# The decay matrices of a gated delta rule: the column term as a bias of the exponentials, the row term as products of 512 columns, and the step in slot 22 instead of slot 1

## The chip, the cores and the metric

One Trainium2 chip, all 8 cores, one launch. The work is split over the cores beforehand, each core runs the same program on its own data, and no core waits for another. The time is that of the slowest core, in microseconds (us) of the device, as the median of several executions.

## What is computed

One layer of a decoder with three parallel head groups (a convolution module, a gated delta rule, cross-attention into a memory), between an input projection and an output projection with a layer norm. The change is in the delta rule. Of the reference, what matters here is this:

```
q, k, v = split(silu(causal_dwconv(qkv)))            # 8 heads of 128
gcum  = cumsum(g)                                     # per head, within a chunk of 64 tokens
decay = exp(where(i >= j, gcum[i] - gcum[j], -inf))   # 64 x 64 per head and chunk
m     = where(i > j, (beta k) k^T * decay, 0)
tinv  = inverse(eye + m)
a_qk  = q k^T * decay
u = tinv-terms of (beta v) - tinv-terms of (beta k exp(gcum)) @ S      # chunk after chunk
o = (q exp(gcum)) @ S + a_qk @ u
S = S * exp(gcum_last) + (k exp(gcum_last - gcum))^T @ u
```

The kernel treats two chunks together, as a tile of 128 tokens, and keeps the transposed matrix: partition = the earlier token (column term, minus gcum), free axis = the later token (row term, plus gcum). Masked places get minus 30000 before the exponential.

## The kernel before

**Heads as stages.** A prompt sequence is shared by two cores, and the delta rule on a core is 16 prompt "heads" n = 0 to 15 of 8 tiles each (0 to 7 are the 8 heads over the first half of the sequence, 8 to 15 the same heads over the core's own half) and n = 16, the sample tokens of all 8 heads. For each n the kernel projects q, k and v (for n of 8 and more also the gate, and at n = 16 the convolution gate), forms the 8 decay tiles and the triangular inverse, and then walks the 8 tiles, because the state of one tile is needed by the next.

**Blocks and slots.** One loop over `b` (-2 to 17) and `j` (0 to 23) is written out for each engine; (b, j) is slot j of block b. Nothing is scheduled at run time: each engine runs its instructions in this order and waits on semaphores. In block b the projection of head b + 2 is issued in 24 equal parts, the "a step" of head b + 1 (`a_step`, table `A_AT`) does one of its parts N, D, T, G, Aq, Qt, L0 to L5, W, X in fixed slots, and the walk (`hop`) does the tiles of heads b and b - 1 in two lanes. `prev(b, j, d)` lets an engine do in slot j what belongs to the slot d earlier: ScalarE follows TensorE by one slot in most things, VectorE by one or two.

**The walk.** A tile of a lane has three hops r = 0, 1, 2. With r = 0 TensorE multiplies keys (L662) and, for own tokens, queries (L664) by the state `Sb`, and VectorE forms the residual (L1098). With r = 1 TensorE applies the inverse (L677, L678), and ScalarE scales into `ubf` (L934). With r = 2 TensorE forms the update (L683, L687), VectorE adds it to the state `Sf` (L1107), and ScalarE casts `Sf` to `Sb` (L947), for which the next r = 0 of that lane waits. In slots 22 and 23 of a block both lanes have r = 2, in slots 0 and 1 of the next r = 0. The first tile of a head below 8 has no L662.

**The decay step D.** TensorE writes 8 tiles of 128 x 128 into PSUM banks 5 and 6: the mask with 4 tiles in one product (L766), then for each tile one product that adds the row term (L772, `ones` against three bf16 parts of gcum) and one that adds the column term (L773, the same parts against minus ones). ScalarE then takes the exponential of both banks in one instruction (L977) into `decT`. GpSimd makes the masked and scaled `decC` of it (L1321, L1324), VectorE multiplies with `decC` (P0, L1153) and `decT` (L1166). TensorE's T step in slot 3 overwrites banks 5 and 6 with transposes (L783, L784) and waits for the exponential; VectorE scales them (L1080).

**Tables of ScalarE.** Silu (L910 for gates, L961 and L966 after the short convolutions) and Exp (L977) stand in different tables. An `ACT_TABLE_LOAD` is put ahead of the first instruction that needs another one. Copies, squares and Tanh need none in this trace.

**GpSimd and SyncE** issue the DMAs: the weights of the projection (L210), and the rows of gcum (`rows`), which SyncE moves from transposed layout into place before heads 0 and 8, and for the samples after the D step of head 8.

Of the kernel before, what the change touches and what calls it, by code (L numbers as in the profile page):

```python
# [53 lines left out]
def build_nc():  # L54
# [99 lines left out]
    with ExitStack() as es:  # L154
        def sem(name):
            return es.enter_context(nc.semaphore(name))
# [144 lines left out]
        trsS = sb(dl2, [8, 3, 128], BF)  # L301
# [83 lines left out]
        for n in range(17):  # L385
            own_ = n >= 8
            for tab, parts in ((A_PE, ["N", "D", "T", "G"] + ["Aq"] * own_ + ["Qt", "P1", "Q1"]
                                + [x + str(k + (x != "Y")) for k in range(1, 6) for x in "PQY" if (x == "Y") or (x == "P" and k < 4) or (x == "Q" and k < 5)] + ["W", "X1", "X"]),
                               (A_DVE, ["c", "T", "P0"] + ["aq"] * own_ + ["Y%d" % k for k in range(1, 6)]),
                               (A_ACT, ["D", "Q0", "P1", "Q1", "P2", "Q2", "P3", "Q3", "P4", "Q4", "Q5", "W", "X1", "Xc", "X"]),  # L390
                               (A_POOL, ["n", "decC", "Y0"])):
                for x in parts:
                    tab[n, x] = len(tab) + 1

        A_AT = {0: "N", 1: "D", 3: "T", 6: "G", 8: "Aq", 9: "Qt", 11: "L0", 12: "L1", 13: "L2", 14: "L3", 15: "L4", 16: "L5", 18: "W", 20: "X"}

        def a_step(b, j):
            n = b + 1
            if 0 <= n <= 16 and j in A_AT and not (n < 8 and A_AT[j] == "Aq"):
                return n, A_AT[j]  # L400
            return None, None
# [128 lines left out]
        wbd = part([128, 16, 16], BF)  # L530
        s_wbd, s_bd, s_bds = sem("s_wbd"), sem("s_bd"), sem("s_bds")
# [15 lines left out]
        with nc.Block() as block:  # L547
# [63 lines left out]
            def _(e):  # L611
# [39 lines left out]
                for b in range(-2, 18):  # L651
                    for j in range(24):
# [100 lines left out]
                        elif what == "D":  # L753
# [11 lines left out]
                            for half_ in range(2):  # L765
                                e.matmul(out=psb[5 + half_][:], lhsT=ident_b, rhs=neg.unsqueeze(1).broadcast_to([128, 4, 128]), start=True, stop=False)  # L766
                                for t in range(4 * half_, 4 * half_ + 4):
                                    h = n % 8
                                    p = 0 if n == 16 else 32 * (h % 4)
                                    row = rowsS[0:3, t, :] if n == 16 else rows[p:p + 3, h // 4, t, :]  # L770
                                    bk = psb[5 + half_][:, 128 * (t % 4):128 * (t % 4) + 128]
                                    e.matmul(out=bk, lhsT=ones_b[p:p + 3, :], rhs=row, start=False, stop=False)  # L772
                                    ins = e.matmul(out=bk, lhsT=row, rhs=nones_b[p:p + 3, :], start=False, stop=t % 4 == 3)  # L773
# [88 lines left out]
            def _(e):  # L862
# [3 lines left out]
                def decays(f, i):  # L866
# [19 lines left out]
                    else:  # L886
                        e.wait_ge(s_gt, f + 1)
                        ins = e.copy(out=trs[:, 3 * f:3 * f + 3, :], in_=v3(by.bitcast(BF)[0:64, 0:384]))
                        if f == 1:
                            ins = e.copy(out=trsS[:], in_=v3(by.bitcast(BF)[0:8, 384:768]))  # L890
                        ins.then_inc(s_trs, 1)

                for b in range(-2, 18):
                    for j in range(24):
# [40 lines left out]
                        if r == 1 and n >= 8:  # L935
                            L, h = n % 2, n % 8
                            if L and ot_no(n, t) == 1:
                                e.wait_ge(s_ctap, 4)
                            if pair_no(n, t // 2) > 1:
                                e.wait_ge(s_on[L], pair_no(n, t // 2) - 1)  # L940
                                e.wait_ge(s_so[L], ot_no(n, t) - 1 - t % 2)
# [29 lines left out]
                        if what == "D":  # L971
# [5 lines left out]
                            e.activation(out=decT[:].rearrange("p t n -> p (t n)"), in_=ps[:, 512 * 5:512 * 7], func=AF.Exp).then_inc(s_aS, 1)  # L977
# [45 lines left out]
            def _(e):  # L1023
# [3 lines left out]
                def decays(f, i):  # L1027
# [46 lines left out]
                    else:  # L1074
                        e.wait_ge(s_stA, f + 1)
# [199 lines left out]
            def _(e):  # L1275
# [14 lines left out]
                for b in range(-2, 18):  # L1290
                    for j in range(24):
# [25 lines left out]
                        if what == "D":  # L1317
# [860 lines left out]
```

## Time and profile before

| | |
|---|---|
| median of 3 runs | 1328.01 us (1327.37 to 1331.43) |
| profiled execution, its own time | 1329.01 us |
| its span on the slowest core (core 0) | 1327.5 us; cores 1309.5 to 1327.5 |
| TensorE / VectorE / ScalarE / GpSimd busy | 80% / 64% / 45% / 44% of the span |
| heads stage (first decay step to last hop) | about 74 to 998 us |

The rows come from the slowest core. Times are counted from the first instruction. In a timeline row "[1.89 <-ACT t L947]" says that the engine was idle 1.89 us before the instruction, and what it waited for last. Matmuls are pipelined: how long one takes is read from start to start, not from its own duration.

### The profile page before, as it was taken

What the parts mean: (1) busy time and instruction counts of PE and PEld (TensorE: products, weight loads), DVE (VectorE), ACT (ScalarE), POOL (GpSimd) and SP (SyncE); (2) the same over time, 40 slices, a digit from 0 to 9 for tenths busy, and PEclk for the clock granted to TensorE, in tenths of its full rate; (3) what the DMA queues carried; (4) which work ended last, traced back from release to release, by engine and by line L of the source; (5) the groups of instructions that cost most, each with busy time, mean ns of one, the idle gap of its engine ahead of it and who ended that gap; (6) DMA issues with size and microseconds to landing.
All of it is one profiled execution on the core that took longest, in us unless ns stands there. A gap on an engine that the chain in (4) does not pass through costs nothing. (4 is left out here: it accounts for less than half of the span.)

```text
span 1327.5 us, 33096 instructions; the slowest of 8 cores (1309.5 to 1327.5 us)
## 1 busy us (share of the span) xinstructions
PE 1058.8 (80%) x11234; PEld 632.6 (48%) x11252; DVE 844.0 (64%) x1593; ACT 598.0 (45%) x1420; POOL 580.8 (44%) x629
## 2 busy tenths in 40 slices
PE   1777998878778788888888899889756877599994
PEld 0445554545454454555555555556543445244442
DVE  0244458788766888767687887765441455457776
ACT  0344555444443443454555555555441555323433
POOL 2032157878788686413144242342311002246753
PEclk9787999989989798999999999899978889699998
DMA  9981131140403322222222222322547658868863
GB/s 141 157 143 18 29 56 18 20 73 17 74 3 55 54 38 35 52 38 35 49 39 40 46 43 52 67 38 50 99 83 120 122 94 162 188 222 239 244 212 115
DMA packets 56067, 112.18 MB, mean 85 GB/s; under 512 B 21072, under 2 KB 35792, under 8 KB 53072
## 3 DMA queue, kind: packets, MB, share of 16 engines
q0 software_dynamic: 23712, 66.79, 30.5%
q1 hardware_dynamic: 32192, 43.28, 11.3%
q8 instruction: 95, 1.56, 0.5%
q14 instruction: 68, 0.56, 0.1%
HBM read 156.38 MB, written 21.07 MB: 134 GB/s over the span
## 5 line engine op out<-in xcount | busy, mean ns | idle before, releaser
L715 PE MATMUL ps<-t 128*128 128x345 bf16 (+3 forms) x2496 | 489.7, 340 | 55.9 <-DMA t<-xp 32.8
L715 PEld LDWEIGHTS ps<-t 128*128 128x128 bf16 x2496 | 232.3, 102 | 198.3 <-issue 62.4
L1198 DVE SCALAR_TENSOR_TENSOR t<-ps,t 128x342 f32<-128x342 f32 (+1 forms) x360 | 204.5, 569 | 101.1 <-ACT t L929 85.5
L1249 DVE SCALAR_TENSOR_TENSOR t<-t 128x1024 f32<-128x1024 f32 x120 | 162.4, 1353 | 4.9
L210 POOL DMA_DIRECT2D t<-w_blk x76 | 45.4, 598 | 236.7 <-PE ps L715 161.3
L1660 PE MATMUL ps<-t 128*128 128x512 bf16 x558 | 130.3, 386 | 5.9 <-DVE t L1845 4.3
L1356 POOL TENSOR_TENSOR t<-t 128x342 bf16<-128x342 bf16 (+1 forms) x72 | 65.4, 908 | 156.5 <-ACT t L961 155.0
L1375 POOL TENSOR_SCALAR t<-t 128x128 f32<-128x128 f32 x120 | 99.3, 828 | 14.2 <-POOL t L1377 11.7
L1178 DVE TENSOR_TENSOR t<-ps,t 128x512 bf16<-128x512 f32 x85 | 58.6, 690 | 71.8 <-PE ps L831 70.5
L929 ACT ACTIVATE t<-ps,t 128x342 f32<-128x342 f32 (+1 forms) x120 | 65.8, 549 | 84.5 <-PE ps L715 83.9
L947 ACT CAST t<-t 128x128 bf16<-128x128 f32 x128 | 38.3, 299 | 138.5 <-DVE t L1107 109.5
L1660 PEld LDWEIGHTS ps<-t 128*128 128x128 bf16 x576 | 54.5, 99 | 70.0 <-issue 8.9
L733 PE MATMUL ps<-t 128*128 128x394 bf16 x384 | 83.4, 338 | 4.0 <-ACT t L1008 2.2
L961 ACT ACTIVATE t<-t 128x342 bf16<-128x342 f32 (+1 forms) x120 | 58.8, 490 | 61.0 <-DVE t L1198 60.6
L1377 POOL TENSOR_TENSOR t<-t 128x128 f32<-128x128 f32 x120 | 75.5, 629 | 17.8
L228 PE MATMUL ps<-t 128*128 128x384 bf16 x384 | 72.4, 346 | 5.4 <-PEq L547 5.4
L662 PE MATMUL ps<-t 128*128 128x128 bf16 x120 | 27.5, 229 | 58.2 <-ACT t L947 57.2
L1080 DVE TENSOR_TENSOR t<-ps,t 128x1024 bf16<-128x1024 bf16 x34 | 41.4, 1217 | 33.6 <-PE ps L784 15.0
L1107 DVE SCALAR_TENSOR_TENSOR t<-t,ps 128x128 f32<-128x128 f32 x120 | 40.3, 340 | 33.5 <-PE ps L687 27.6
L1389 POOL TENSOR_TENSOR t<-t 128x2 f32<-128x2 f32 x32 | 22.4, 701 | 79.6 <-DVE t L1257 79.6
L228 PEld LDWEIGHTS ps<-t 128*128 128x128 bf16 x384 | 39.3, 103 | 37.5 <-issue 16.5
L1339 POOL TENSOR_TENSOR t<-t 64x512 bf16<-64x512 bf16 x34 | 43.4, 1276 | 26.5 <-DVE t L1153 23.7
(254 smaller groups left out, 2026.8 us busy)
## 6 DMA issues: line engine op xcount, KB each, us to landing
t<-w_blk POOLq DMA_DIRECT2D x76, 512.0 KB, 5.3
t<-xres SPq DMA_DIRECT2D x18, 512.0 KB, 5.2
t<-sdelta SPq DMA_DIRECT2D x16, 512.0 KB, 7.1
odelta_s<-t SPq DMA_DIRECT2D x16, 512.0 KB, 4.9
y<-t SPq DMA_DIRECT2D x8, 1024.0 KB, 4.6
t<-w_out POOLq DMA_DIRECT2D x3, 2048.0 KB, 28.0
t<-xo POOLq DMA_DIRECT2D x2, 2364.0 KB, 66.6
t<-ck POOLq DMA_DIRECT2D x4, 1024.0 KB, 9.8
```

The costliest lines, as they stand in the source:

```text
L228: ins = e.matmul(out=psb[bank][:, 0:n], lhsT=wt(w)[:, k, :], rhs=xO[:, k, c0:c0 + n], start=k == 0, stop=k == 15)
L715: ins = e.matmul(out=psb[ci % 2][:, 0:n_], lhsT=wt(w)[:, k, :], rhs=m[:, k, c0:c0 + n_], start=k == 0, stop=k == 15)
L733: ins = e.matmul(out=psb[4][:, 0:w], lhsT=wt(("C", c, x))[:, k, :], rhs=xO[:, k, c0:c0 + w], start=k == 0, stop=k == 15)
L929: e.activation(out=acc[CONVN[c] % 2][:, 0:w], in_=bk[:, 3:3 + w], func=AF.Copy, scale=pv[:, PV_QW + 4 * fc + 3:PV_QW + 4 * fc + 4]).then_i ...
L961: e.activation(out=dst[:, 342 * jj:342 * jj + w], in_=acc[CONVN[c] % 2][:, 0:w], func=AF.Silu).then_inc(s_sil, 1)
L1178: e.tensor_tensor(out=Yn[:].rearrange("p t n -> p (t n)"), in0=psb[7], in1=Yb[(k - 1) % 2][:].rearrange("p t n -> p (t n)"), op=ALU.add).t ...
L1198: ins = e.scalar_tensor_tensor(out=av[:, 0:w], in0=bk[:, q:q + w], scalar=pv[:, PV_QW + 4 * fc + q:PV_QW + 4 * fc + q + 1], in1=av[:, 0:w] ...
L1249: o.inc(e.scalar_tensor_tensor(out=hv, in0=src, scalar=cw, in1=hv, op0=ALU.mult, op1=ALU.add))
L1356: e.tensor_tensor(out=dst[:, a0:a0 + w], in0=q[:, a0:a0 + w], in1=q[:, a0:a0 + w], op=ALU.mult).then_inc(s_sqr, 1)
L1375: o.inc(e.tensor_scalar(out=utap[:], in0=usamp[:, :, q:q + 8], scalar1=cw, scalar2=None, op0=ALU.mult))
L1377: ins = e.tensor_tensor(out=hs, in0=hs, in1=utap[:], op=ALU.add)
L1660: ins = e.matmul(out=psb[OB[u]][:], lhsT=mixT[:, k, 128 * ti:128 * ti + 128], rhs=wo[k // 4][:, k % 4, 512 * nb:512 * nb + 512], start=k = ...
```

## The change

The products with the column term are gone. Instead ScalarE takes 8 exponentials of 128 columns, one per tile, each with minus gcum as its bias of one value per partition; `ngc` holds these, made by one small VectorE instruction in each of the two decay preparations. The row terms of four tiles are one product of 512 columns. The D step of head n (2 to 16, and 1) stands in slot 22 of block n - 2, one block earlier than its N, and no longer in slot 1 of block n - 1; head 0 keeps its place. GpSimd's `decC` hangs on N's turn, one slot earlier than before. The sample rows of gcum are staged in `osb[0]`, and ScalarE waits for their DMA before it first writes there.

```diff
-        trsS = sb(dl2, [8, 3, 128], BF)
+        trsS = osb[0][0:8, :, :].rearrange("p x n -> p (x n)")[:, 0:192].bitcast(BF).rearrange("p (r n) -> p r n", n=128)
...
-        A_AT = {0: "N", 1: "D", 3: "T", 6: "G", ...
+        A_AT = {0: "N", 3: "T", 6: "G", ...
         def a_step(b, j):
             n = b + 1
+            if (b, j) == (-1, 1):
+                return 0, "D"
+            if j == 22 and 1 <= n + 1 <= 16:
+                return n + 1, "D"
...
+        ngc = sb(dl2, [128, NT, 8])
...
                             for half_ in range(2):
+                                h, ts = n % 8, slice(4 * half_, 4 * half_ + 4)
+                                p = 0 if n == 16 else 32 * (h % 4)
+                                four = rowsS[0:3, ts, :] if n == 16 else rows[p:p + 3, h // 4, ts, :]
                                 e.matmul(out=psb[5 + half_][:], lhsT=ident_b, rhs=neg..., start=True, stop=False)
-                                for t in range(4 * half_, 4 * half_ + 4):
-                                    ...
-                                    e.matmul(out=bk, lhsT=ones_b[p:p + 3, :], rhs=row, start=False, stop=False)
-                                    ins = e.matmul(out=bk, lhsT=row, rhs=nones_b[p:p + 3, :], start=False, stop=t % 4 == 3)
+                                ins = e.matmul(out=psb[5 + half_][:], lhsT=ones_b[p:p + 3, :], rhs=four, start=False, stop=True)
...
+                            if not L and ot_no(n, t) == 1:
+                                e.wait_ge(s_rows2, 16 * 27)
...
-                            e.activation(out=decT[:]..., in_=ps[:, 512 * 5:512 * 7], func=AF.Exp).then_inc(s_aS, 1)
+                            if n % 8 == 0:
+                                e.wait_ge(s_stD, min(n // 8 + 1, 2))
+                            for t in range(8):
+                                ins = e.activation(out=decT[:, t, :], in_=ps[:, 2560 + 128 * t:2688 + 128 * t], func=AF.Exp, bias=tok(ngc, n)[:, t:t + 1])
+                            ins.then_inc(s_aS, 1)
...
+                        e.tensor_scalar(out=ngc[:, r, :], in0=gc_[:, r, :], scalar1=-1.0, scalar2=None, op0=ALU.mult)
...
-                        if what == "D":
+                        if what == "N":
                             e.wait_ge(s_aS, A_ACT[n, "D"])
```

TensorE from slot 23 of block 8 into slot 2 of block 9, before. L683 is the update of slot 23, L662 and L664 the keys and queries of slots 0 and 1, L748 and L751 the N step of head 10, L766 to L773 its D step (L772 and L773 alternate eight times in all), L677 slot 2.

```order
L683 MATMUL ps<-t 128x128 [waits s_bub1]
L715 MATMUL ps<-t 128x384 x8
L662 MATMUL ps<-t 128x128 [waits s_bsb0,s_oos0]
L664 MATMUL ps<-t 128x128
L715 MATMUL ps<-t 128x345 [waits s_w0,s_ptap]
L715 MATMUL ps<-t 128x345 x7
L748 MATMUL ps<-t 128x1 [waits s_psqr,s_aACT]
L748 MATMUL ps<-t 128x1 x7
L751 MATMUL ps<-t 128x1 x8
L662 MATMUL ps<-t 128x128 [waits s_bsb1]
L664 MATMUL ps<-t 128x128
L715 MATMUL ps<-t 128x345 x8
```

The changed kernel there (L774 and L775 are the D step, L688 is what was L683, L667 and L669 what were L662 and L664, L720 what was L715, L753 and L756 the N step):

```order
L774 MATMUL ps<-t 128x512 [waits s_aACT]
L775 MATMUL ps<-t 128x512
L774 MATMUL ps<-t 128x512
L775 MATMUL ps<-t 128x512
L688 MATMUL ps<-t 128x128 [waits s_bub1]
L720 MATMUL ps<-t 128x384 x8
L667 MATMUL ps<-t 128x128 [waits s_bsb0,s_oos0]
L669 MATMUL ps<-t 128x128
L720 MATMUL ps<-t 128x345 [waits s_w0,s_ptap]
L720 MATMUL ps<-t 128x345 x7
L753 MATMUL ps<-t 128x1 [waits s_psqr,s_aACT]
L667 MATMUL ps<-t 128x128 [waits s_bsb1]
```

The D step of four products now stands ahead of slot 23's update, and nothing of it is left between slot 1 and slot 2, where the 18 products stood behind the last row of the first piece.

ScalarE at the same place, before. L910 is Silu on a gate, L947 the cast of the state (semaphore 0 for one lane, 1 for the other), L966 a Silu, L1020 a square, L929 the start of a short convolution, L977 the exponential.

```order
L934 ACTIVATE t<-ps,t 128x128 [waits s_bum1]
L947 CAST t<-t 128x128 [waits s_bsf0]
L910 ACTIVATE t<-ps 128x384 [waits s_pj]
L947 CAST t<-t 128x128 [waits s_bsf1]
L966 ACTIVATE t<-t 128x128 [waits s_pcvS]
L1020 ACTIVATE t<-t 128x128 [waits s_oos0,s_oon0,s_oso0]
L929 ACTIVATE t<-ps,t 128x342 [waits s_pj,s_psil]
L977 ACTIVATE t<-ps 128x1024 [waits s_aPE,s_aPOOL,s_aDVE]
L934 ACTIVATE t<-ps,t 128x128 [waits s_bum0]
```

And in the changed kernel (L984 are the exponentials, L936, L951, L912, L970, L1028, L931 what were L934, L947, L910, L966, L1020, L929):

```order
L936 ACTIVATE t<-ps,t 128x128 [waits s_bum1]
L951 CAST t<-t 128x128 [waits s_bsf0]
L984 ACTIVATE t<-ps,t 128x128 [waits s_aPE,s_aPOOL,s_aDVE]
L984 ACTIVATE t<-ps,t 128x128 x7
L912 ACTIVATE t<-ps 128x384 [waits s_pj]
L951 CAST t<-t 128x128 [waits s_bsf1]
L970 ACTIVATE t<-t 128x128 [waits s_pcvS]
L1028 ACTIVATE t<-t 128x128 [waits s_oos0,s_oon0,s_oso0]
L931 ACTIVATE t<-ps,t 128x342 [waits s_pj,s_psil]
L936 ACTIVATE t<-ps,t 128x128 [waits s_bum0]
```

The exponentials moved ahead of a Silu on a gate and of the cast of the second lane. They stand so for heads 9 to 16 (for head 8 too, but there the second lane starts a head that needs no keys times state); for heads 2 to 7 the row between exponentials and cast is a start of a short convolution, not a Silu.

## Rows read from the trace of the kernel before

**Rows 1.** The page's busy times: engine, us (share) xinstructions.

```profile
PE 1058.8 (80%) x11234; PEld 632.6 (48%) x11252; DVE 844.0 (64%) x1593; ACT 598.0 (45%) x1420; POOL 580.8 (44%) x629
```

**Rows 2.** Windows: the heads stage (us, five engines busy, then clock, DMA share, GB/s).

```profile
74.00:998.00 924.00, 767.23 (x9195) 480.78 (x9192) 644.37 (x1248) 455.16 (x1165) 448.65 (x514) 0.93 0.27 48
```

**Rows 3.** Waits of TensorE, 70 to 940 us: waiting, released by, total, times, longest.

```profile
PE ps L662 <- ACT t L947: 50.8, 37, 7.8
PE ps L783 <- ACT t L977: 0.9, 2, 0.5
```

**Rows 4.** Timeline of TensorE, slot 23 to slot 2 around head 10's D.

```profile
598.29 0.22 PE L683 MATMUL ps<-t 128*128 128x128 bf16 x1
601.34 0.22 PE L662 MATMUL ps<-t 128*128 128x128 bf16 x1
602.63 0.38 PE L766 MATMUL ps<-t 128*128 128x512 bf16 x1
602.94 0.22 PE L772 MATMUL ps<-t 3*128 3x128 bf16 x1
604.15 0.21 PE L772 MATMUL ps<-t 3*128 3x128 bf16 x1
604.21 0.21 PE L773 MATMUL ps<-t 3*128 3x128 bf16 x1
604.36 0.24 PE L677 MATMUL ps<-t 64*64 64x128 bf16 x1
604.70 1.35 PE L715 MATMUL ps<-t 128*128 128x345 bf16 x8
614.00 0.22 PE L662 MATMUL ps<-t 128*128 128x128 bf16 x1 [1.89 <-ACT t L947]
615.32 2.18 PE L715 MATMUL ps<-t 128*128 128x345 bf16 x8 [1.05 <-DVE t L1198]
```

**Rows 5.** Timeline of ScalarE there, to 613.5 us.

```profile
599.90 0.49 ACT L910 ACTIVATE t<-ps 128x384 bf16<-128x384 f32 x1 [1.83 <-PE ps L715]
600.29 0.29 ACT L947 CAST t<-t 128x128 bf16<-128x128 f32 x1
...
604.62 1.28 ACT L977 ACT_TABLE_LOAD   x1 [1.12 <-PE ps L773]
605.91 1.02 ACT L977 ACTIVATE t<-ps 128x1024 f32<-128x1024 f32 x1
...
608.28 0.36 ACT L934 ACTIVATE t<-ps,t 128x128 bf16<-128x128 f32 x1
608.53 0.37 ACT L942 ACTIVATE t<-ps,t 128x128 f32<-128x128 f32 x1
608.92 1.28 ACT L961 ACT_TABLE_LOAD   x1
...
613.45 0.30 ACT L947 CAST t<-t 128x128 bf16<-128x128 f32 x1 [2.74 <-DVE t L1107]
```

**Rows 6.** The update and the keys of rows 4 for head 16.

```profile
931.67 0.22 PE L683 MATMUL ps<-t 128*128 128x128 bf16 x1
...
934.27 0.22 PE L662 MATMUL ps<-t 128*128 128x128 bf16 x1
```

**Rows 7.** The same for head 5.

```profile
304.29 0.22 PE L683 MATMUL ps<-t 128*128 128x128 bf16 x1
306.89 0.22 PE L662 MATMUL ps<-t 128*128 128x128 bf16 x1
```

**Rows 8.** A run of 512-column products on TensorE, output projection.

```profile
1161.35 3.40 PE L1660 MATMUL ps<-t 128*128 128x512 bf16 x15 [0.16 <-issue]
```

**Rows 9.** Windows behind two waits of TensorE, columns as in rows 2.

```profile
615.70:619.00 3.30, 3.30 (x20) 2.20 (x19) 2.10 (x6) 1.27 (x6) 0.75 (x1) 0.50 0.48 97
898.00:905.00 7.00, 7.00 (x57) 4.33 (x56) 5.58 (x10) 2.51 (x10) 2.80 (x4) 1.00 0.43 75
```

**Rows 10.** VectorE when it scales head 10's transposes.

```profile
608.89 1.23 DVE L1080 TENSOR_TENSOR t<-ps,t 128x1024 bf16<-128x1024 bf16 x1 [2.26 <-PE ps L687]
```

More of the change, by code:

```diff
@@ L386, in build_nc @@
             own_ = n >= 8
-            for tab, parts in ((A_PE, ["N", "D", "T", "G"] + ["Aq"] * own_ + ["Qt", "P1", "Q1"]
+            for tab, parts in ((A_PE, (["D", "N"] if n else ["N", "D"]) + ["T", "G"] + ["Aq"] * own_ + ["Qt", "P1", "Q1"]
                                 + [x + str(k + (x != "Y")) for k in range(1, 6) for x in "PQY" if (x == "Y") or (x == "P" and k < 4) or (x == "Q" and k < 5)] + ["W", "X1", "X"]),
@@ L393, in build_nc @@
                     tab[n, x] = len(tab) + 1
-        A_AT = {0: "N", 1: "D", 3: "T", 6: "G", 8: "Aq", 9: "Qt", 11: "L0", 12: "L1", 13: "L2", 14: "L3", 15: "L4", 16: "L5", 18: "W", 20: "X"}
+        A_AT = {0: "N", 3: "T", 6: "G", 8: "Aq", 9: "Qt", 11: "L0", 12: "L1", 13: "L2", 14: "L3", 15: "L4", 16: "L5", 18: "W", 20: "X"}
         def a_step(b, j):
             n = b + 1
+            if (b, j) == (-1, 1):
+                return 0, "D"
+            if j == 22 and 1 <= n + 1 <= 16:
+                return n + 1, "D"
             if 0 <= n <= 16 and j in A_AT and not (n < 8 and A_AT[j] == "Aq"):
@@ L765, in _ @@
                             for half_ in range(2):
+                                h, ts = n % 8, slice(4 * half_, 4 * half_ + 4)
+                                p = 0 if n == 16 else 32 * (h % 4)
+                                four = rowsS[0:3, ts, :] if n == 16 else rows[p:p + 3, h // 4, ts, :]
                                 e.matmul(out=psb[5 + half_][:], lhsT=ident_b, rhs=neg.unsqueeze(1).broadcast_to([128, 4, 128]), start=True, stop=False)
-                                for t in range(4 * half_, 4 * half_ + 4):
[L768 to L771, printed above, removed]
-                                    e.matmul(out=bk, lhsT=ones_b[p:p + 3, :], rhs=row, start=False, stop=False)
-                                    ins = e.matmul(out=bk, lhsT=row, rhs=nones_b[p:p + 3, :], start=False, stop=t % 4 == 3)
+                                ins = e.matmul(out=psb[5 + half_][:], lhsT=ones_b[p:p + 3, :], rhs=four, start=False, stop=True)
                             ins.then_inc(s_aPE, 1)
@@ L889, in decays @@
                         if f == 1:
-                            ins = e.copy(out=trsS[:], in_=v3(by.bitcast(BF)[0:8, 384:768]))
+                            ins = e.copy(out=trsS, in_=v3(by.bitcast(BF)[0:8, 384:768]))
                         ins.then_inc(s_trs, 1)
@@ L976, in _ @@
                                     e.wait_ge(s_aD, A_DVE[n - 1, "aq"])
-                            e.activation(out=decT[:].rearrange("p t n -> p (t n)"), in_=ps[:, 512 * 5:512 * 7], func=AF.Exp).then_inc(s_aS, 1)
+                            if n % 8 == 0:
[3 more added lines that the diff above has]
+                            ins.then_inc(s_aS, 1)
                         elif what == "Qt":
```

## The prediction

> **What bounds the kernel now.** I read the page's busy times first, then the stretches, the waits, and last the timelines of TensorE and ScalarE around one D step. TensorE is busy 80% of the span, every other engine 64% or less [rows 1]. The heads stage is 924 of the 1327.5 us, with TensorE busy 767 us of it; what is behind it begins when the last hop is done, so a delay in the heads stage is paid in full. The stretch is in [rows 2]. TensorE runs its written order without a break except where a hop or a convolution holds it up. The largest of these waits is that of the keys times state (L662) for the cast of the state on ScalarE (L947), 50.8 us in 37 waits, while the wait for the exponential itself, at the transposes, is 0.9 us in all [rows 3]. So there are two prices: work taken off TensorE counts nearly in full where it is the one that runs, and work on ScalarE counts only where a hop waits for the cast behind it.
>
> In the timeline the reader is to see how tight a hop is. Head 10's D begins at 602.63 and the next product starts at 604.36: 1.73 us [rows 4]. All eight D steps of heads 9 to 16 take 1.72 or 1.73 us. From slot 23's update (L683, 598.29) to slot 1's keys times state (L662, 601.34) TensorE needs 3.05 us, without a wait [rows 4]. In that time ScalarE does Silu on a gate (599.90) and the cast (600.29), each as soon as its input is there [rows 5].
>
> **What TensorE saves.** The D step loses 8 row products and 8 column products and gets two of 512 columns and three rows. The trace has no such product. Below, its price is that of a plain 512-column one, 3.40 us for 15 with the last one's tail, 0.216 from start to start [rows 8]; four of these make 0.87. Above, each change between 128 and 3 rows costs: from L766 to L772 it is 0.31 and not 0.216, from the last L773 to L677 it is 0.15 and not the 0.06 from L772 to L773 [rows 4]. That is 0.1 for each of four changes, and 1.26 us for the step. I take 1.26, since those rows are the same change of rows at the same place; the saving is 0.47 us a head (0.86 at best). For heads 9 to 16, where TensorE is the engine that runs at this place, 8 x 0.47 = **-3.8 us** (-6.9 at best).
>
> **What ScalarE does instead, and who stands behind it.** Moving D puts the exponentials ahead of slot 0's Silu and of slot 0's cast, which the second lane needs in slot 1. I count from T0, the start of slot 23's update, which directly follows D:
>
> - From the start of the product after D to the table load: 604.62 - 604.36 = 0.26, and 0.02 more for a last product that is longer, 0.28.
> - Load to exponential, 605.91 - 604.62 = 1.29.
> - Eight exponentials of 128 columns. The nearest rows are ScalarE instructions of 128 columns out of PSUM with one value per partition (L934, L942): 0.25 from start to start, the last 0.37. Together 7 x 0.25 + 0.36 = 2.11, against 1.02 for the one of 1024.
> - Silu on a gate needs its table back: 0.02 from the end of the instruction before (608.53 + 0.37, load at 608.92), and 1.29 as above. Before, this load stood in slot 4, ahead of L961, with no cast close behind.
> - Silu to cast, start to start, 0.39; the cast 0.30; from its end to L662, 614.00 - 613.75 = 0.25.
>
> All from [rows 4, 5]. The sum is 5.93 us. TensorE would be there after 3.05, so **it waits 2.9 us in slot 1**. The same interval is 3.05 for head 9 as for head 10, 3.10 to 3.24 for the five heads behind them and 2.60 for head 16 [rows 6]: 24.5 in all. 8 x 5.93 - 24.5 = **+23.0 us**. Bounds: with exponentials of 0.13 each (1.02 divided by 8, no cost per instruction) it is 5.0 a head, +15.5; with 0.36 each and no overlap it is 6.8, +30.
>
> A rule speaks against the load's price. The Trainium skill, "ScalarE: Activation LUTs", section "What ACT_TABLE_LOAD costs", gives 2.66 us for a switch, 1.28 for the load and 1.38 for a drain. This trace disagrees: from load to the instruction 1.29, and 0.02 between the instruction before and the load. By the page the sum would have 2.7 us more a head.
>
> **Heads 1 to 8.** For odd heads below 8 (3, 5, 7) the cast is needed in slot 1 too, but what stands between is L929, no Silu: 0.28 + 1.29 + 8 x 0.25 + 0.44 + 0.30 + 0.25 = 4.56. TensorE's interval is 2.60 at head 5 [rows 7], and read in the same way 3.36 at head 7 and 2.79 at head 3: waits of 2.0, 1.2 and 1.8. For even heads a new head starts in slot 1 without L662, and no cast is late; only at head 8 the projection of slot 2 wants its bank from the late Silu, about 1.2. Sum +6.2 at worst; at best nothing of it and 8 x 0.47 saved, -3.8. In this part VectorE, with the long convolution, holds TensorE up again and again, and gets time back in such a wait. I take **+1**.
>
> **The clock.** A wait of this length has a second price. Of the 12 waits of 2.2 us and more between 160 and 950 us, 11 have a stretch at half clock (0.50, the level of 1.2 GHz) that begins in or right behind them; only the one that ends at 897.00 has none. The windows show such a stretch at 615.7, there behind two waits of 1.89 and 1.05 together, and the full clock behind 897 [rows 4, 9]. At half clock 8 products of 345 columns take 2.18 and not 1.35 us [rows 4], and a stretch of 3.3 us in which TensorE is busy throughout [rows 9] does half its work: 1.7 us lost. Slots 1 and 2 are such work, in which TensorE waits for nobody. 8 x 1.7 x 11/12 = **+12 us**, between 0 and 13.6.
>
> **What is free.** One slot earlier for `decC` on GpSimd, and the T step that no longer waits for the exponential: 0.9 us at most [rows 3]. That D leaves slot 1 brings T nearer to slot 1; VectorE has 2.26 us idle ahead of L1080 [rows 10] and takes that in. The two `ngc` instructions of 64 and 72 elements are a fraction of a microsecond, once. The wait for the sample rows stands in block 8, and their DMA is issued after head 8's D in block 6, two blocks earlier. SyncE's queue gets the rows of heads 8 on three slots sooner, none later. I take 0 for these; without their cover the largest would cost 1 us.
>
> **Sum.** +23.0 - 3.8 + 1 + 12 = +32 us. On the profiled execution's own 1329.0 that is 1361; the median of the runs is 1 us lower: **1360 us**.
>
> **The rivals.**
> *Waits, no clock.* The clock stays up behind the new waits, as it did behind the one at 897 [rows 9]: 1329 + 20 - 1 = 1348. Against it stand the 11 of 12.
> *Half taken back.* VectorE uses the waits for the taps of the long convolution (L1249), and the later waits of TensorE, 1.89 and 1.05 in head 10's block [rows 4], become shorter. Half of 23 and little of the clock: +10 to +15, 1340. Against it: these waits begin with L1080, which is held up by TensorE's transposes and not by a backlog, as VectorE's idle 2.26 us show [rows 10].
> *Faster.* The same mechanism to the full: every later wait in the block shrinks by what slot 1 waits, because the tap and the scaling behind the transposes are what the next L662 waits for (VectorE from 608.89 on [rows 10], the cast at 613.45 [rows 5]), and D saves its 0.47 in 17 heads: 1328 - 8 = 1320. It decides from the point where more than 2.4 of the 2.9 us come back in each block. The later waits of a block are long enough for it, but their place in the order speaks against it.
> *Dearer switches.* A switch also empties the engine, and costs the 1.29 of its load once more where short instructions stand around it: 2 x 1.29 in 8 heads, 1360 + 21 = 1381. The 0.02 ahead of the load at 608.92 speaks against it [rows 5]. The page named above states such a drain.
> *No saving.* If the three-row product is slow, so that D stays at 1.7 us, the forecast is 4 us higher, within the range.
>
> **How the numbers follow.** Forecast with waits and clock, 1350 to 1370: 0.58. Waits without clock, 1343 to 1350: 0.15. Half taken back, 1333 to 1343: 0.11. Dearer switches or worse, above 1370: 0.04. Faster, around 1320: 0.09. No difference: 0.03. Something within 0.3% (4 us) of 1328 is about what a measurement of this kernel cannot tell from no change. So faster 0.09, same 0.03, slower 0.88. A range from 1337 to 1370 leaves out the faster cases, no difference, the dearer switches and a part of the half-way case: about 0.2. The forecast alone is 1350 to 1370.
>
> **What would show it.** In the changed profile: a D step of 1.2 us (L774 to L688); two table loads a head as before, the second now ahead of L912; eight L984 of 0.25 from start to start; waits of L667 for L951 of 2.5 to 3.3 us in slot 1 of heads 9 to 16, where there were none, and of 1 to 2 us at heads 3, 5 and 7; half-clock stretches behind most of the long ones; the waits in slots 6 and 12 as before. If L667 starts in slot 1 without a wait, or VectorE's idle time ahead of its scaling is gone and the waits behind it too, the forecast is wrong.

## The result, and the profile after

The changed kernel took 1377.8 and 1378.7 us in the two executions that no die-wide fall of the clock disturbed (median of all four 1389.7; before: 1327.9). The ratio is 1.037, with a 95% interval of 1.033 to 1.040: about **+50 us** where +32 were forecast. The time lies above the range.

The page of after: busy times of the engines.

```profile
PE 1068.6 (78%) x10996; PEld 625.4 (45%) x11014; DVE 845.9 (61%) x1595; ACT 619.3 (45%) x1541; POOL 576.4 (42%) x629
```

Against [rows 1], ScalarE's busy time has grown the most, by 21 us. TensorE executes some 240 instructions fewer and is yet busy 10 us longer; the mean granted clock of the slowest core is 0.910, and was 0.923.

The profile places the loss when the time is cut at the N steps of head 8 and of head 16. Both windows begin at 69.40, where head 0's N step starts in the changed kernel; before, it started at 67.84, so 1.6 us of the first difference arose ahead of it. Windows of before and of after (us; busy times of TensorE, its weight loads, VectorE, ScalarE, GpSimd; clock, DMA share, GB/s):

```profile
69.40:482.80 413.40, 335.25 (x4097) 208.62 (x4098) 281.63 (x478) 188.86 (x396) 266.54 (x315) 0.91 0.28 45
482.80:933.70 450.90, 394.06 (x4519) 244.41 (x4517) 334.75 (x696) 238.96 (x681) 165.41 (x179) 0.97 0.25 45
```

```profile
69.40:502.20 432.80, 346.16 (x4003) 207.37 (x4001) 284.14 (x481) 201.49 (x458) 264.58 (x317) 0.88 0.27 44
502.20:979.80 477.60, 397.54 (x4407) 239.94 (x4406) 334.48 (x694) 246.85 (x736) 163.07 (x177) 0.96 0.24 42
```

From such windows, cut to 1 us each, the difference divides into three. Idle is the window less TensorE's busy time; "clock" is busy time times (1 - granted clock); "work" is what is left.

| | heads 0 to 8 | heads 8 to 16 | both |
|---|---|---|---|
| forecast | +1 | +31 | +32 |
| measured | **+19.4** | +26.7 | +46.1 |
| of it idle | +8.5 | +23.2 (forecast +23.0) | +31.7 |
| clock | **+12.9** | +5.9 (forecast +12) | +18.8 |
| work | -2.0 | -2.4 (forecast -3.8) | -4.4 |

Behind head 16's N step another 2.6 us are lost, and 48.7 is the difference of the spans (1376.2 and 1327.5). The last of the eight forecast waits, that of head 16, lies behind its N step too (3.40 us, at 983.83): the second stretch holds seven of them, 19.0 us, and 0.98 us for head 8's bank. That its idle time comes to +23.2 against a forecast of +23.0 for all eight is in part chance.

The table compares two single cores, core 0 before and core 6 after. The mean of all eight cores, each from its own N step to its own, says more:

| mean of 8 cores | start to head 0 | heads 0 to 8 | heads 8 to 16 | behind |
|---|---|---|---|---|
| before | 68.3 | 413.1 | 448.7 | 389.4 |
| changed | +0.9 | **+18.4** | +28.3 | +3.1 |
| of it idle | | +9.9 | +20.8 | |
| clock | | +11.8 | +10.7 | |
| work | | -3.2 | -3.3 | |

The 28.3 and 3.1 us together are 31.4, where the prediction had 31 for heads 9 to 16. What is missing lies in the early heads.

**The place the prediction worked out.** TensorE around head 10's D, after; it answers to [rows 4]:

```profile
622.30 0.38 PE L774 MATMUL ps<-t 128*128 128x512 bf16 x1
622.61 0.39 PE L775 MATMUL ps<-t 3*128 3x512 bf16 x1
...
623.57 0.23 PE L688 MATMUL ps<-t 128*128 128x128 bf16 x1
...
629.42 0.22 PE L667 MATMUL ps<-t 128*128 128x128 bf16 x1 [2.66 <-ACT t L951]
...
629.53 1.68 PE L720 MATMUL ps<-t 128*128 128x345 bf16 x7
```

And ScalarE, after; it answers to [rows 5]:

```profile
623.82 1.28 ACT L984 ACT_TABLE_LOAD   x1 [1.75 <-PE ps L775]
625.12 2.17 ACT L984 ACTIVATE t<-ps,t 128x128 f32<-128x128 f32 x8
627.31 1.28 ACT L912 ACT_TABLE_LOAD   x1
628.60 0.49 ACT L912 ACTIVATE t<-ps 128x384 bf16<-128x384 f32 x1
628.99 0.29 ACT L951 CAST t<-t 128x128 bf16<-128x128 f32 x1
```

D takes 623.57 - 622.30 = 1.27 us (forecast 1.26, [rows 4] before: 1.73). Each link of the chain on ScalarE is there at its size: load 0.25 behind the update, 1.30 to the exponentials, 2.17 for eight (forecast 2.11), 0.02 to the next load, 1.29 to the Silu, 0.39 to the cast, 0.43 to L667: 5.85 where 5.93 were forecast. The eight waits of slot 1 are 2.66 to 2.87 and, for head 16, 3.40: 22.4 in all.

**The place it did not.** Head 4, where the lane has no cast to wait for in slot 1. ScalarE and then VectorE, before:

```profile
253.81 0.49 ACT L1008 ACTIVATE t<-ps 128x394 f32<-128x394 f32 x1
254.39 0.53 ACT L1010 ACTIVATE t<-t 128x394 f32<-128x394 f32 x1
254.83 0.53 ACT L929 ACTIVATE t<-ps,t 128x340 f32<-128x340 f32 x1
```

```profile
253.18 0.59 DVE L1107 SCALAR_TENSOR_TENSOR t<-t,ps 128x128 f32<-128x128 f32 x2
255.53 1.25 DVE L1198 SCALAR_TENSOR_TENSOR t<-ps,t 128x340 f32<-128x340 f32 x2 [1.75 <-ACT t L929]
```

After (L1016, L931, L1116, L1207 are what were L1008, L929, L1107, L1198), ScalarE, VectorE, TensorE:

```profile
267.02 1.28 ACT L984 ACT_TABLE_LOAD   x1
268.31 2.17 ACT L984 ACTIVATE t<-ps,t 128x128 f32<-128x128 f32 x8
270.32 0.55 ACT L1016 ACTIVATE t<-ps 128x394 f32<-128x394 f32 x1
270.97 0.53 ACT L1018 ACTIVATE t<-t 128x394 f32<-128x394 f32 x1
271.40 0.53 ACT L931 ACTIVATE t<-ps,t 128x340 f32<-128x340 f32 x1
```

```profile
266.28 0.64 DVE L1116 SCALAR_TENSOR_TENSOR t<-t,ps 128x128 f32<-128x128 f32 x2
272.10 1.25 DVE L1207 SCALAR_TENSOR_TENSOR t<-ps,t 128x340 f32<-128x340 f32 x2 [5.18 <-ACT t L931]
```

```profile
271.02 0.66 PE L738 MATMUL ps<-t 128*128 128x394 bf16 x3 [2.79 <-ACT t L1016]
...
275.14 0.28 PE L682 MATMUL ps<-t 64*64 64x128 bf16 x1 [1.12 <-DVE t L1107]
275.36 0.31 PE L683 MATMUL ps<-t 128*64 128x128 bf16 x1
275.61 1.33 PE L720 MATMUL ps<-t 128*128 128x345 bf16 x4
```

The load and the exponentials stand ahead of the Tanh (L1016) and the start of a short convolution (L931) too. VectorE, which is the late engine in this part, stands idle 5.18 us where it stood 1.75; TensorE waits 2.79 for the Tanh that empties the convolution's bank, and once more for VectorE's residual (L1107). Behind it four products of 345 columns take 1.33 us, not 0.75: the granted clock is 0.50 from 271.7 on, for 10.2 us. The sum of the waits says the same of the whole stage: between 160 and 500 us VectorE waits 39.9 us for L931, before 17.2 between 160 and 480:

```profile
DVE t L1207 <- ACT t L931: 39.9, 18, 6.3
```

```profile
DVE t L1198 <- ACT t L929: 17.2, 15, 2.3
```

By the windows above, VectorE's idle time up to head 8 grows from 131.8 to 148.7 us: 17 of these 23 us are left when its other waits have given something back.

The waits that the prediction did count in the early heads are there as well: 2.60, 1.69 and 0.93 us for the cast in slot 1 of heads 3, 5 and 7 (before: 0.22 and none), and the 0.98 at head 8.

TensorE's waits after, 70 to 990 us, against [rows 3]:

```profile
PE ps L667 <- ACT t L951: 67.1, 44, 5.2
...
PE ps L682 <- DVE t L1107: 13.6, 14, 3.1
PE ps L682 <- DVE t L1111: 11.3, 6, 4.4
PE ps L688 <- ACT t L946: 6.7, 4, 4.4
PE ps L738 <- ACT t L1016: 4.2, 2, 2.8
```

### The profile page after: what moved, and what is told of

It is laid out like the page before. It is cut to its first block and busy times, and to the rows that moved or that the text cites. A ratio compares the mean times of both kernels' runs of the same rounds, so it can differ in the third digit from the quotient of the medians.

```text
span 1376.2 us, 32747 instructions; the slowest of 8 cores (1358.8 to 1376.2 us)
## 1 busy us (share of the span) xinstructions
PE 1068.6 (78%) x10996; PEld 625.4 (45%) x11014; DVE 845.9 (61%) x1595; ACT 619.3 (45%) x1541; POOL 576.4 (42%) x629
## 3 DMA queue, kind: packets, MB, share of 16 engines
q1 hardware_dynamic: 32192, 43.28, 10.7%
## 5 line engine op out<-in xcount | busy, mean ns | idle before, releaser
L720 PE MATMUL ps<-t 128*128 128x345 bf16 (+3 forms) x2496 | 496.6, 343 | 62.9 <-DMA t<-xp 35.1
L720 PEld LDWEIGHTS ps<-t 128*128 128x128 bf16 x2496 | 233.9, 103 | 208.6 <-issue 71.7
L1207 DVE SCALAR_TENSOR_TENSOR t<-ps,t 128x342 f32<-128x342 f32 (+1 forms) x360 | 204.3, 568 | 135.3 <-ACT t L931 118.9
L1258 DVE SCALAR_TENSOR_TENSOR t<-t 128x1024 f32<-128x1024 f32 x120 | 165.3, 1378 | 5.0
L1365 POOL TENSOR_TENSOR t<-t 128x342 bf16<-128x342 bf16 (+1 forms) x72 | 60.7, 842 | 165.2 <-ACT t L965 163.7
L931 ACT ACTIVATE t<-ps,t 128x342 f32<-128x342 f32 (+1 forms) x120 | 66.2, 552 | 92.0 <-PE ps L720 91.5
L951 ACT CAST t<-t 128x128 bf16<-128x128 f32 x128 | 38.5, 301 | 137.4 <-DVE t L1116 111.1
L738 PE MATMUL ps<-t 128*128 128x394 bf16 x384 | 88.7, 354 | 6.3 <-ACT t L1016 4.2
L1669 PEld LDWEIGHTS ps<-t 128*128 128x128 bf16 x576 | 54.5, 99 | 70.1 <-issue 9.1
L667 PE MATMUL ps<-t 128*128 128x128 bf16 x120 | 27.5, 229 | 72.8 <-ACT t L951 72.5
L1116 DVE SCALAR_TENSOR_TENSOR t<-t,ps 128x128 f32<-128x128 f32 x120 | 40.6, 340 | 41.8 <-PE ps L692 31.8
L1089 DVE TENSOR_TENSOR t<-ps,t 128x1024 bf16<-128x1024 bf16 x34 | 41.4, 1217 | 27.4 <-PE ps L786 14.1
L228 PEld LDWEIGHTS ps<-t 128*128 128x128 bf16 x384 | 39.1, 103 | 37.1 <-issue 15.7
L738 PEld LDWEIGHTS ps<-t 128*128 128x128 bf16 x384 | 39.3, 104 | 35.1 <-issue 12.4
## 6 DMA issues: line engine op xcount, KB each, us to landing
t<-w_out POOLq DMA_DIRECT2D x3, 2048.0 KB, 28.3
t<-ck POOLq DMA_DIRECT2D x4, 1024.0 KB, 10.2
```

What stands on the lines that cost most here:

```text
L228: ins = e.matmul(out=psb[bank][:, 0:n], lhsT=wt(w)[:, k, :], rhs=xO[:, k, c0:c0 + n], start=k == 0, stop=k == 15)
L720: ins = e.matmul(out=psb[ci % 2][:, 0:n_], lhsT=wt(w)[:, k, :], rhs=m[:, k, c0:c0 + n_], start=k == 0, stop=k == 15)
L738: ins = e.matmul(out=psb[4][:, 0:w], lhsT=wt(("C", c, x))[:, k, :], rhs=xO[:, k, c0:c0 + w], start=k == 0, stop=k == 15)
L931: e.activation(out=acc[CONVN[c] % 2][:, 0:w], in_=bk[:, 3:3 + w], func=AF.Copy, scale=pv[:, PV_QW + 4 * fc + 3:PV_QW + 4 * fc + 4]).then_i ...
L1207: ins = e.scalar_tensor_tensor(out=av[:, 0:w], in0=bk[:, q:q + w], scalar=pv[:, PV_QW + 4 * fc + q:PV_QW + 4 * fc + q + 1], in1=av[:, 0:w] ...
L1258: o.inc(e.scalar_tensor_tensor(out=hv, in0=src, scalar=cw, in1=hv, op0=ALU.mult, op1=ALU.add))
```

## The experiments

Twelve kernels. Their lines differ from the changed kernel's by a few numbers; N(8) and N(16) are the starts of those heads' N steps against the kernel before, on the slowest core of the profiled executions (the changed kernel: +19.4 and +46.1). One core is a rough measure: in one execution the cores differ by 1 to 11 us in the length of a stretch. The table gives the mean of the eight cores, against before's 413.1 and 448.7 us:

| | heads 0 to 8 | heads 8 to 16 |
|---|---|---|
| changed kernel | +18.4 | +28.3 |
| 1, D in slot 1 | +7.4 | +0.1 |
| 2, the move alone | +13.4 | +30.0 |
| 3, exponentials later | +3.4 | +27.4 |
| 4, slot 22 for heads 9 to 16 | +6.0 | +28.6 |
| 5, 3 with `decC` in slot 3 | +3.3 | +15.1 |
| 6, changed, `decC` in slot 3 | +18.6 | +28.3 |
| 7, cast first | +16.2 | +25.6 |
| 8, cast first, `decC` in slot 3 | +19.3 | +15.2 |
| 10, exponentials behind the squares | +7.9 | +14.8 |
| 11, D twice | +6.1 | +12.4 |
| 12, D shorter | +6.1 | -1.8 |

By the spread of the cores each of these is uncertain by 1 to 2 us.

**1. Bias and 512-column products, but D back in slot 1**, and `decC` back on D's turn, in slot 3.

```diff
-            if j == 22 and 1 <= n + 1 <= 16:
-                return n + 1, "D"
+            if j == 1 and 0 <= n <= 16:
+                return n, "D"
...
-                        if what == "N":
+                        if what == "D":
```

> The new products and the eight biased exponentials, but the D step back in slot 1 and GpSimd's part back on it. Theory A (the place on ScalarE is what costs: a state cast, a gate's Silu or the start of a short convolution queued behind the exponentials in slots 23 and 0): near the kernel before, 1320 to 1334 us, no waits of L667 for L951 in slot 1, at most about 0.6 us a head at slot 4 because the exponentials take 1.15 us longer. Theory B (the eight exponentials themselves cost, wherever they stand): 1350 us or more.

Measured: 1334.3 us, ratio 1.0054 (1.0038 to 1.0071); N(8) +5.1, N(16) +5.6. D takes 1.27 us. So nearly all of the loss is the move, of D with its exponentials and of `decC`; the other half of the change is not a gain but costs 0.5%, all of it in the early heads. Saving 0.47 us a head on TensorE is not seen in the time.

**2. The move alone**, with the 18 products and one exponential of before. Against the changed kernel, in part:

```diff
-                            for t in range(8):
-                                ins = e.activation(out=decT[:, t, :], ..., func=AF.Exp, bias=tok(ngc, n)[:, t:t + 1])
+                            e.activation(out=decT[:]..., in_=ps[:, 512 * 5:512 * 7], func=AF.Exp).then_inc(s_aS, 1)
```

> The kernel before with its 18 products and its one exponential of 1024 columns, only the D step moved to slot 22. Theory A: the chain to slot 1's keys is 1.1 us shorter than in the changed kernel, so waits of about 1.6 us in slot 1 of heads 9 to 16, and VectorE late by about 2 us a head in heads 2 to 7: 1350 to 1370 us. Theory B: within 1325 to 1335.

Measured: 1365.8 and 1366.7 us, without an interval; N(8) +11.3, N(16) +44.2. The waits of slot 1 are 1.4 to 1.8 (2.2 for head 16), shorter by the 1.1 us that eight exponentials are longer than one, as the chain says. But heads 8 to 16 ("the own heads", since these run on the core's own half) lose no less than in the changed kernel, +30.0 for +28.3 in the mean of the cores: D is 0.47 us longer in slot 22, and waits of 2.3 to 5.0 us for the scaling on ScalarE (L946) stand in heads 13 to 16.

**3. The exponentials one slot later**, in ScalarE's slot 0 behind Silu and cast.

```diff
-                        n, what = a_step(*prev(b, j, 1))
+                        n, what = a_step(*prev(b, j, 2))
+                        if what != "D":
+                            n, what = a_step(*prev(b, j, 1))
+                            what = None if what == "D" else what
```

> The changed kernel, D on TensorE still in slot 22, but ScalarE takes the exponentials one slot later, in slot 0 behind the Silu and the cast of the second lane. Theory A: the waits in slot 1 are gone, VectorE gets the start of the short convolution in time; what is left is the saving on TensorE: 1316 to 1330 us. Theory C (the D step's leaving slot 1 costs, since it covered VectorE's work there): still 1350 us or more.

Measured: 1359.7 us, ratio 1.0241 (1.0224 to 1.0258). N(8) is **+1.9**: the early heads are nearly healed, idle and clock both, and VectorE's waits for L931 are back at 18.3 us between 160 and 482. The waits of slot 1 in the own heads are gone, and yet N(16) is +29.7. The place shows why (GpSimd, head 14; L1402 is the power that a lane's norm needs, L1334 and L1337 make `decC`; then TensorE):

```profile
846.36 0.69 POOL L1402 TENSOR_TENSOR t<-t 128x2 f32<-128x2 f32 x1 [0.18 <-DVE t L1270]
847.03 1.89 POOL L1334 TENSOR_TENSOR t<-t 128x1024 bf16<-128x1024 f32 x1
849.07 2.91 POOL L1337 TENSOR_TENSOR t<-t 128x1024 bf16<-128x1024 bf16 x1
852.20 0.69 POOL L1402 TENSOR_TENSOR t<-t 128x2 f32<-128x2 f32 x1 [0.22 <-DVE t L1270]
```

```profile
852.99 0.27 PE L688 MATMUL ps<-t 128*128 128x128 bf16 x1 [3.54 <-ACT t L946]
```

`decC`, which the prediction called free one slot earlier, stands between the powers of the two lanes; the second norm, its scaling on ScalarE and the update are late by it. Before, both powers came first:

```profile
829.35 0.69 POOL L1389 TENSOR_TENSOR t<-t 128x2 f32<-128x2 f32 x1
831.31 0.69 POOL L1389 TENSOR_TENSOR t<-t 128x2 f32<-128x2 f32 x1 [1.27 <-DVE t L1257]
831.98 1.90 POOL L1321 TENSOR_TENSOR t<-t 128x1024 bf16<-128x1024 f32 x1
```

**4. Slot 22 for heads 9 to 16 only** (D of heads 0 to 8 in slot 1, their `decC` in slot 3).

```diff
-            if (b, j) == (-1, 1):
-                return 0, "D"
-            if j == 22 and 1 <= n + 1 <= 16:
+            if j == 1 and 0 <= n <= 8:
+                return n, "D"
+            if j == 22 and 9 <= n + 1 <= 16:
...
-                        if what == "N":
+                        if what == "N" and n >= 9 or what == "D" and n <= 8:
```

> The changed kernel with slot 22 for heads 9 to 16 only; heads 1 to 8 have the D step in slot 1. By the trace of the changed kernel the early heads hold about 19 us of its loss (the N step of head 7 stands 22.9 us later than before) and the late ones the rest: 1353 to 1364 us. If the late heads hold all of it, 1372 to 1380; if the early ones do, under 1345.

Measured: 1363.7 us, ratio 1.0281 (1.0261 to 1.03); N(8) +9.3, N(16) +37.9. So the move costs the own heads 28.6 here, as in the changed kernel, and leaving D of the early heads in slot 1 takes 12 of their 18 us away (mean of the cores). What is left there, +6.0, is what experiment 1 has too.

**5. Experiment 3 with `decC` in slot 3, where it was before.**

```diff
-                        n, what = a_step(*prev(b, j, 2))
+                        n, what = a_step(*prev(b, j, 3))
                         if what == "N":
```

> The kernel with the exponentials one slot later, and besides GpSimd makes decC in slot 3 as in the kernel before, behind the power of both lanes (L1402) and not between the two. Theory D (in slot 2 decC stands 4 us ahead of the second lane's power, and ScalarE's scaling into osb (L946) and TensorE's update (L688) wait for that): the waits of L688 for L946 in heads 11 to 16, 2.4 to 5.0 us each there, shrink below 1 us, and the time falls by 15 to 25 us, to 1330 to 1345 us. If these waits come from the exponentials ahead of ScalarE's squares, or from D's leaving slot 1, nothing changes: 1355 to 1362 us.

Measured: 1347.2 us, ratio 1.016 (1.0144 to 1.0176): 12 us better than experiment 3 (11 by the ratios), by this one queue. N(8) +3.9, N(16) +18.9.

**6. The changed kernel with `decC` in slot 3**, the same edit.

> The changed kernel with only GpSimd's decC put back into slot 3. Theory D: the waits of L688 for L946 (6.7 us in all up to 990 us, the longest 4.4) go, the waits in slot 1 of 2.7 us stay; 4 to 12 us less than the changed kernel, 1366 to 1374 us. If GpSimd's order has no part in it: 1376 to 1380 us.

Measured: 1375.7 us, ratio 1.038 (1.0357 to 1.0402), the same as the changed kernel. The waits for the scaling shrink to 0.6 and less, and the time stays. While the wait of slot 1 stands, `decC` runs beside it and costs nothing: two delays that lie beside each other are not a sum.

**7. Slot 0's cast ahead of the Silu on a gate and of its table load.**

```diff
+                            if j == 0 and n < 17 and (x == 3 or n == 16):
+                                late_.append(c)
+                                continue
...
                             e.copy(out=Sb[:, n % 2, :], in_=Sf[:, h, :]).then_inc(s_sb[n % 2], 1)
+                        for c in late_:
+                            ...
+                            e.activation(out=mixT[...], in_=psb[CI[c] % 2][:, 0:384], func=AF.Silu).then_inc(s_tap, 1)
```

> The changed kernel, but in slot 0 ScalarE casts the state of the second lane ahead of the gate's Silu and its table load (heads 9 to 16 only). By the chain of the prediction the cast is then 1.29 + 0.39 = 1.7 us earlier, the waits in slot 1 fall from 2.7 to about 1.0 us, and with 8 of them and less of the half clock the time falls by 13 to 22 us, to 1356 to 1365 us. If the table load doesn't stand in the chain, 1376 to 1380 us.

Measured: 1367.3 and 1369.5 us, ratio 1.0317 (1.0295 to 1.0339). The waits of slot 1 fall from 2.7 to between 0.86 and 1.07 us (head 16: from 3.40 to 1.60), as the chain without a load and a Silu gives. Of these 14 us some 7 to 10 arrive in the time, and only 2.7 in the own heads' stretch: waits for the scaling of 2.3 to 5.0 us come up in heads 12 to 16.

**8. Both** (7 with `decC` in slot 3).

> The changed kernel with both edits, the cast of the state ahead of the gate's Silu in slot 0 and decC back in slot 3. With the cast first alone, waits of L688 for L946 of 2.4 to 5.0 us came up in heads 12 to 16. If these are GpSimd's decC ahead of the power, they go, and the time is 8 to 14 us less than that run's 1367, 1353 to 1360 us. If they are ScalarE's squares behind the exponentials, 1364 to 1368.

Measured: 1361.3 us, ratio 1.0255 (1.0227 to 1.0283), 7 (by the times) to 8 us (by the ratios) better than 7 alone, and 10 in the own heads' stretch. `decC` costs as soon as the wait that hid it is shorter.

**9. Experiment 1 with one exponential** (leaves out the column term).

```diff
-                            for t in range(8):
-                                ins = e.activation(..., func=AF.Exp, bias=tok(ngc, n)[:, t:t + 1])
+                            e.activation(out=decT[:]..., in_=ps[:, 512 * 5:512 * 7], func=AF.Exp).then_inc(s_aS, 1)
```

> The kernel with the new products and the D step in slot 1, but one exponential of 1024 columns without a bias; it leaves the column term out of the decay, so that only the length on ScalarE differs (1.0 and not 2.2 us). If the longer exponentials took back what TensorE saves (waits of 0.54 us of the transposes in eight heads, more in the early ones), the time falls by 6 to 14 us, to 1318 to 1328 us. If the 0.5 us a head saved on TensorE is worth nothing by itself: within 2 us of the run with eight exponentials, 1332 to 1336.

Measured: ratio 1.0058 (1.0037 to 1.0078), the same as experiment 1. So the 1.1 us of longer exponentials are not what takes back D's saving. (Its profiled execution took four times as long for a reason that is not known, so there are no rows of it.)

**10. The exponentials behind slot 1's squares**, `decC` in slot 3, D on TensorE still in slot 22.

```diff
+                        n, what = a_step(*prev(b, j, 3))
+                        if what == "D":
+                            ...     # the eight exponentials, now the last of ScalarE's slot
```

> The changed kernel with D on TensorE in slot 22, ScalarE's exponentials at the end of slot 1, behind both lanes' casts and both squares, and decC in slot 3. By the theory (what costs is what stands behind the exponentials on ScalarE) nothing that a hop waits for is behind them but the start of the short convolution, 1.7 us late where VectorE has 3 us idle: 1320 to 1332 us, no waits of L667 in slot 1 nor of L682 in slot 3. If D's place on TensorE in slot 22 costs by itself: 1340 us or more.

Measured: 1350.0 us, ratio 1.0166 (1.0144 to 1.0188); N(8) +8.5, N(16) +22.6. ScalarE's queue in slots 23 to 1 is as before up to the squares, and 22 us are still lost. That TensorE's own place of D costs something is the reading that the next experiment tests.

**11. D twice.** Experiment 1, and TensorE issues the same four products also in slot 22 of the block before, for heads 2 to 16. Nobody waits for them; they themselves wait only for what D in slot 22 waits for, and no row of the profile shows such a wait in the heads.

> The bias kernel with D in slot 1 (1334), and TensorE issues the four products of D a second time, in slot 22 of the block before, for heads 2 to 16; nobody waits for these. They take 1.27 us, 15 times. Theory of the lost cover: slot 22 has no slack, so the time there is paid in full, +19 us, 1348 to 1356, and that alone is what the kernels with D in slot 22 and late exponentials (1347, 1350) have lost, since D's leaving slot 1 gives nothing back. Rival: it is the queues of ScalarE and GpSimd that still cost in those kernels, and TensorE's time in slot 22 lies beside other work: under 1342.

Measured: 1345.6 us, ratio 1.0133 (1.0117 to 1.0148), 11 us above experiment 1. The windows of the profile tell where:

```profile
68.74:489.81 421.07, 341.84 (x4027) 205.16 (x4025) 285.88 (x481) 198.06 (x455) 265.39 (x317) 0.91 0.28 45
489.81:951.15 461.34, 401.00 (x4439) 240.90 (x4437) 329.38 (x694) 246.26 (x736) 166.03 (x177) 0.97 0.25 44
```

Experiment 1 needs 420.6 and 451.4 us for the same two stretches. In the own heads the addition costs 9.9 us (12.3 in the mean of the cores), and 8 x 1.27 = 10.2: paid in full. In the early heads it costs 0.5 of 8.9 (in the mean nothing). But experiment 1 has a stop of TensorE of some 4 us in this stretch that this kernel has not (last section), so 4 us or more of the 8.9 may be paid there too; that TensorE's time is free in the early heads isn't shown.

**12. D shorter.** Experiment 9 with only the two mask products (leaves out the row term and the column term).

> The kernel with D in slot 1 and one exponential (1332 to 1340, ratio 1.006), and of the D step only the two products of the mask: the row term is left out too, so the decay is not computed. D takes about 0.45 instead of 1.27 us, 17 times. Theory of the lost cover: what D takes in slot 1 lies beside the chain from the norm to the scaling, a shorter D only lengthens a wait behind it: ratio 1.002 to 1.006, 1331 to 1336. Rival: TensorE is the engine that runs there, as the prediction assumed, and 0.82 us are saved 17 times: ratio 0.995 to 0.997, 1321 to 1325.

Measured: 1334.1 us, ratio 1.0056 (1.0033 to 1.008), the same as experiment 9. D takes 0.53 us where it took 1.27, and this work taken off TensorE in slot 1 gives nothing that the time shows. In its profile the own heads' waits for the scaling are 8.6 us (490 to 936 us), in experiment 1 3.0 (490 to 950 us; waiting, released by, total, times, longest; experiment 12, then experiment 1):

```profile
PE ps L686 <- ACT t L943: 8.6, 6, 2.9
```

```profile
PE ps L686 <- ACT t L944: 3.0, 2, 2.6
```

D in slot 1 stood beside the chain from VectorE's norm over GpSimd's power to ScalarE's scaling, for which the hop waits in slot 4 and after. Shorten D there, or take it away, and part of it comes back as a wait. The cover isn't complete: the own heads are 4.5 us shorter here than in experiment 1 on the slowest core, and 1.9 in the mean of the cores, where 8 x 0.74 = 5.9 were taken off. But the exponentials are shorter too, and T no longer waits for them (4.1 us in that stretch of experiment 1). What each is worth alone can't be said, since experiment 9 has no readable profile.

No version beats the kernel before; the best with D in slot 22 is experiment 5.

## Why the prediction was wrong

**Right: the D step and the chain.** 1.27 for 1.26 us; 5.85 for 5.93; eight waits of 22.4 for 23.0. Experiments 2, 7 and 3 shorten the chain by one exponential, by a load and a Silu, and wholly, and the waits follow: 1.4 to 1.8, 0.9 to 1.1 (2.2 and 1.6 for head 16), none. The drain that the Trainium skill states in "ScalarE: Activation LUTs", section "What ACT_TABLE_LOAD costs", isn't there: 0.02 us ahead of the load at 627.31 and 1.29 behind it.

**The step that failed: heads 1 to 8, "I take +1".** The measured cost is +18.4 in the mean of the cores: +9.9 of idle time and +11.8 of clock, less 3.2 of work. The step counted only who waits for the cast and for head 8's bank, at +6.2 "at worst"; these waits came at 6.2 us (2.60, 1.69, 0.93 and 0.98), but it let VectorE get "time back in such a wait". VectorE is itself a customer of ScalarE's queue: L931 stood behind the load and the exponentials. VectorE was held up 3.4 us more in head 4 and 22.7 us more in the stretch read above, and the Tanh came late with it. Experiment 3 moves nothing but these exponentials (by one slot) and takes the +18.4 to +3.4. How much of the 15 us is VectorE's late start, the Tanh or the cast wasn't separated. That VectorE has idle time in hand was read at head 10 [rows 10] and carried over to the early heads; at head 4 its idle time of before, 1.75 us, was itself a wait for L929.

**The clock.** +12 for heads 9 to 16. Between the two slowest cores it is +5.9, but before's core 0 is the one of the eight that lost most to the clock there (13.1 us, the others 6.6 to 11.2). The mean of the cores goes from 9.3 to 20.0: +10.7, near the forecast. Behind six of the eight waits of slot 1 there is a stretch at half clock. For heads 1 to 8 the term was left out, and there it is +11.8: as much of the miss as the idle time.

**Wrong, but hidden: "what is free".** `decC` one slot earlier was priced at 0, and at 1 us uncovered. Uncovered it is 12 us (experiments 3 and 5), 7 to 8 behind a shortened wait (7 and 8), and 0 in the changed kernel (6). What T nearer to slot 1 costs by itself wasn't tested. And D gave up a cover in slot 1, where its time lay beside another chain (experiment 12).

**Wrong: where TensorE's time counts.** "For heads 9 to 16, where TensorE is the engine that runs at this place" holds for slot 22, where 1.27 us are paid in full (experiment 11), not for slot 1, where taking time off is hardly seen (1, 9 and 12). A step was moved from where its time is mostly covered to where it is not. In the changed kernel this lies under the larger waits; experiments 5 and 10 show it: 13 and 16 us above experiment 1. With experiment 8 they are three kernels with D in slot 22, `decC` in slot 3 and nothing or little left of the wait in slot 1, and all three lose 15 us in the own heads (15.1, 14.8, 15.2), where D's second copy alone cost 12.3. That the forecast for these heads still came out near 31 is thus partly luck: a price left out lay beneath a wait that was counted.

**Open.** Why experiments 1, 9 and 12 are all 0.5% slower than before. In 1 and 12 the loss lies in heads 0 to 8 (+7.4 and +6.1), and part of it is a stop of TensorE for no semaphore (below). How the some 3 us that D's time doesn't explain in experiment 5's own heads divide among the waits for the residual (L1111, 10.3 us) and for the scaling (9.7 us) wasn't separated.

## What to carry to other kernels

When an instruction is moved ahead in an in-order queue, list every instruction that it passes until its old place, and for each the engine that waits for it: the obvious customer may be the smaller part. Ask of the old place what the moved work ran beside, since its time may have been free there, and of the new place whether it is. Price hidden edits without their cover as well: `decC` was 0 or 12 us, according to whether another wait stood beside it. And compare more than one core: between the two slowest the clock's part in heads 8 to 16 read +5.9 us, over all eight +10.7.

## What the runs showed of the hardware

TensorE stops now and then for 3 to 5 us in the middle of a run of equal products with no semaphore to wait for. Experiment 1, head 2's block:

```profile
189.96 0.32 PE L831 MATMUL ps<-t 64*64 64x64 bf16 x9
194.22 0.41 PE L831 MATMUL ps<-t 64*64 64x64 bf16 x7 [3.93 <-issue]
```

Experiments 1, 4 and 12 have one of 3.8 to 4.2 us at about 195 us, on seven or eight of the eight cores (2.8 to 4.5 us there); the kernel before has none there on any. Nor has experiment 11, whose instructions are those of experiment 1 and four more in a head. One of 2.8 to 4.8 us near 960 to 1010 us is in before and in most of the others. So an edit that adds or takes away instructions can move, add or remove such a stop. What it is the profile does not say, and no run tested it.

Switches between 3 and 128 rows cost time: the D step of four products of 512 columns is 1.27 us, though [rows 8] give 0.216 a product, 0.87 in all. 0.1 us for each of four changes of rows, read from 128-column products, gave 1.26. In experiment 12, where two products of 128 rows follow each other, the second starts 0.216 behind the first. And eight exponentials of 128 columns with a bias per partition, back to back out of PSUM, are 2.17 us where one of 1024 is 1.02: 0.16 us for each further instruction.
